# GpSimd's pooling mixer in half-size instructions, two buffers for its split products, and subtractions moved from GpSimd to VectorE

**Profiler page.** The page is one execution under the profiler, slowest core; times in us unless marked ns, Lnnn a source line. Parts: engine busy times, 40 slices in busy tenths (PEclk is TensorE's granted clock), DMA queues, the critical chain, the costliest instruction groups (busy, mean ns, idle before and its releaser), DMA issues.

```text
span 1315.5 us, 21778 instructions
## 1 busy us (share of the span) xinstructions
PE 1261.0 (96%) x7739; PEld 1156.9 (88%) x7739; DVE 1035.2 (79%) x1506; ACT 592.9 (45%) x1029; POOL 668.4 (51%) x503
## 2 busy tenths in 40 slices
PE   6999999999998899989999999999999999999996
PEld 2589999999987778888999999999999988888885
DVE  6455899894567688879887878787875779888898
ACT  5732224545445734555444444444443455345430
POOL 1001999744343011329888888788877874200011
PEclk9999999999999999999999999999999999999999
DMA  9532332473225532203363535444543679945892
GB/s 359 157 88 84 90 94 67 136 240 81 81 81 192 192 113 97 80 33 106 99 204 129 175 120 196 137 160 141 179 147 133 199 238 366 355 134 188 293 322 108
DMA packets 164851, 210.28 MB, mean 160 GB/s; under 512 B 10567, under 2 KB 102819, under 8 KB 164515
## 3 DMA queue, kind: packets, MB, share of 16 engines
q1 hardware_dynamic: 164286, 204.47, 47.4%
q0 software_dynamic: 288, 4.72, 0.9%
q10 hardware_dynamic: 197, 0.06, 0.0%
HBM read 161.49 MB, written 47.72 MB: 159 GB/s over the span
## 4 chain that ended last, share of the span: by engine, by line
PE 51%; POOL 2%; DVE 1%; issue 1%; ACT 0%; POOLq 0%
PE ps L1609 11%; PE ps L1607 11%; PE ps L1608 11%; PE ps L1640 6%; PE ps L1642 6%; PE ps L1641 6%; POOL tlo L2264 0%; POOL ulo L2264 0%; POOL xlo L2264 0%; POOL dwlo L2264 0%; POOL xwlo L2264 0%; PE ps L1166 0%; POOL wsum L2465 0%; DVE z L3275 0%; DVE z L3274 0%
## 5 line engine op out<-in xcount | busy, mean ns | idle before, releaser
L3089 DVE SCALAR_TENSOR_TENSOR ps<-gs,taps,ps 128x945 f32<-128x945 f32 (+2 forms) x176 | 215.7, 1226 | 10.0 <-ACT ps L2042 4.6
L2407 POOL TENSOR_TENSOR rstd<-mv,neghalf 128x1 f32<-128x1 f32 x27 | 25.1, 928 | 258.2 <-DVE mv L3266 156.9
L1259 PE MATMUL ps<-h1hi,whi 128*128 128x384 f32 x432 | 152.9, 354 | 2.7 <-DVE wlo L2603 2.7
L1259 PE MATMUL ps<-h1lo,whi 128*128 128x384 f32 x432 | 145.2, 336 | 0.0
L1259 PE MATMUL ps<-h1hi,wlo 128*128 128x384 f32 x432 | 145.1, 336 | 0.0
L1640 PE MATMUL ps<-dwhi,uhi 128*128 128x512 f32 x290 | 113.1, 390 | 1.3 <-POOL dwlo L2264 1.3
L1642 PE MATMUL ps<-dwhi,ulo 128*128 128x512 f32 x290 | 112.9, 389 | 0.0
L1641 PE MATMUL ps<-dwlo,uhi 128*128 128x512 f32 x290 | 112.8, 389 | 0.0
L1607 PE MATMUL ps<-thi,xhi 128*128 128x288 f32 x320 | 94.3, 295 | 2.0 <-issue 1.1
L2264 POOL TENSOR_TENSOR wlo<-raw,whi 128x512 fp32r<-128x512 f32 x44 | 61.9, 1408 | 65.4 <-ACT whi L1712 29.7
L1609 PE MATMUL ps<-thi,wlo 128*128 128x288 f32 x320 | 94.4, 295 | 0.0
(11 more groups left out here) (444 smaller groups left out, 3998.8 us busy)
## 6 DMA issues: line engine op xcount, KB each, us to landing
raw<-in_w_up SPq DMA_DIRECT2D x78, 256.0 KB, 4.7
u_rows<-val SPq DMA_DIRECT2D x22, 576.0 KB, 2.9
adaw<-in_w_ada SPq DMA_DIRECT2D x24, 512.0 KB, 4.0
st<-in_w_down SPq DMA_DIRECT2D x22, 512.0 KB, 4.3
t_rows<-st SPq DMA_DIRECT2D x11, 1024.0 KB, 4.6
raw<-in_w_in SPq DMA_DIRECT2D x40, 256.0 KB, 4.4
w_raw<-in_w_down SPq DMA_DIRECT2D x33, 256.0 KB, 5.3
v_raw<-u_rows SPq DMA_DIRECT2D x33, 256.0 KB, 4.8
```

Source lines behind the costliest of these rows:

```text
L1259: last = mm(ps[:, bank, 0:GN], a[:, n % 2, k * P:(k + 1) * P], b[:, kk, grp(g)], start=(kk == 0 and a is whi and b is h1hi), stop=(kk == K ...
L2407: tt(rstd[:, j % 4, :], mv[:, j % 4, 1:2], neghalf[:, 0, :], ALU.pow).then_inc(rstd_ready, 1)
L3089: step(stt(a3[:, ro, co], g3[:, ri, ci], taps[:, tap:tap + 1], a3[:, ro, co], ALU.mult, ALU.add), 2 + m)
```

**Starting point.**

- median of 3 runs: 1315.87 us (1314.62 to 1321.92)
- the profiled execution: 1317.26 us, its span 1315.5 us
- TensorE matmuls: 1261.0 us busy (96% of the span)
- VectorE: 1035.2 us busy (79%)
- ScalarE: 592.9 us busy (45%)
- GpSimd: 668.4 us busy (51%)
- granted TensorE clock, whole span: 0.994 of full speed

**Task.**

```python
proj = h @ p['w_in']                       # 2576 columns: pooling 512, q, k, v, o 512 each, gates
xp = proj[..., :o1]

def pool_mixer(xp, w_pool, pool_scale):    # windows 2, 4, 8, 16
    for gi, win in enumerate(POOL_WINDOWS):
        xg = grp[..., gi, :]
        outs.append(window_mean(window_mean(xg, win, 1), win, 2) - xg)
    y = jnp.stack(outs, axis=-2)
    y = jnp.einsum('brwgc,gcd->brwgd', y, w_pool)
    return y.reshape(B, R * W, POOL_W) * pool_scale

ada = jax.nn.silu(cond) @ p['w_ada'] + p['b_ada']
mix = jnp.concatenate([pool_out, ml_out], axis=-1) @ p['w_out']
```

**Change tried.**

1. In the mixer, each addition, product and difference over the latent tokens becomes two instructions over half of the rows or columns (`in_two`); the short ones over the context stay whole.
2. The split pooled products have two buffers (`pohi`, `polo`) in place of three, used in turn, none of them in `poolA` or `poolB`.
3. The low parts of the pooled products (`po_lo`, twelve of 128x384) and of the weights of units 28 to 31 (`lo`, 128x512) go from GpSimd to VectorE.
4. `ADA_UNITS` is set anew: units 15 to 23 hold 16 accumulation steps in place of 6, units 24 to 30 hold 8 in place of 18.

```diff
-U_LO = 28
+U_LO = 32
 ADA_FIRST = 8
-ADA_UNITS = {4: 2, 6: 2, 7: 1, 8: 1, 9: 2, 10: 2, 11: 1, 12: 2, 13: 1, 14: 2, 15: 1, 16: 2, 17: 1, 18: 1, 19: 1,
-             24: 2, 25: 3, 26: 3, 27: 3, 28: 3, 29: 3, 30: 1}
+ADA_UNITS = {4: 2, 6: 2, 7: 1, 8: 1, 9: 2, 10: 2, 11: 1, 12: 2, 13: 1, 14: 2, 15: 3, 16: 2, 17: 2, 18: 1, 19: 2,
+             20: 1, 21: 2, 22: 1, 23: 2, 24: 1, 25: 2, 26: 1, 27: 1, 28: 1, 29: 1, 30: 1}
...
-        pohi = [place(f"pohi{r}", [P, GN], at, F32R) for r, at in enumerate((past_graw, past_graw + 4 * GN, hacc_at))]
-        polo = [place(f"polo{r}", [P, GN], at, F32R) for r, at in enumerate((hacc_at + 16384, M0 - 4 * GN, hacc_at + 4 * GN))]
+        pohi = [place(f"pohi{r}", [P, GN], at, F32R) for r, at in enumerate((past_graw, past_graw + 4 * GN))]
+        polo = [place(f"polo{r}", [P, GN], at, F32R) for r, at in enumerate((hacc_at + 16384, M0 - 4 * GN))]
...
             def po_evac(j):
                 act.wait_ge(pe_pool, j + 1)
-                g, r = j // 3, j % 3
+                g, r = j // 3, j % 2
                 if j >= 2:
                     act.wait_ge(polo_ready, j - 1)
                 fn(po[j % 2][:, :], pool_bank(j), ACT.Copy, scale=colv[:, V_PS + g:V_PS + g + 1]).then_inc(po_ready, 1)
                 act.wait_ge(po_ready, j + 1)
-                if j == 2:
-                    act.wait_ge(pool_y, 4)
-                elif j >= 3:
-                    act.wait_ge(po_out[r], 32 * g)
+                if j >= 2:
+                    act.wait_ge(po_out[r], 32 * (j // 2))
                 fn(pohi[r][:, :], po[j % 2][:, :], ACT.Copy).then_inc(pohi_ready, 1)
...
+                def in_two(out, x, y, op):
+                    half = out.shape[1] // 2
+                    tt(out[:, 0:half], x[:, 0:half], y[:, 0:half], op)
+                    return tt(out[:, half:], x[:, half:], y[:, half:], op)
...
-                            link(tt(grid(b, -ext, n_r), grid(a, -ext - far, n_r), grid(a, far - ext, n_r), ALU.add))
+                            link(in_two(grid(b, -ext, n_r), grid(a, -ext - far, n_r), grid(a, far - ext, n_r), ALU.add))
...
-                link(tt(mid, res, bc(invt[:, g, 0:GRID_H].unsqueeze(2), [P, GRID_H, GRID_W]), ALU.mult))
-                link(tt(res, mid, bc(invt[:, g, GRID_H:GRID_H + GRID_W].unsqueeze(1), [P, GRID_H, GRID_W]), ALU.mult))
+                link(in_two(mid, res, bc(invt[:, g, 0:GRID_H].unsqueeze(2), [P, GRID_H, GRID_W]), ALU.mult))
+                link(in_two(res, mid, bc(invt[:, g, GRID_H:GRID_H + GRID_W].unsqueeze(1), [P, GRID_H, GRID_W]), ALU.mult))
...
-                link(tt(xl, res, xl, ALU.subtract))
+                link(in_two(xl, res, xl, ALU.subtract))
...
             for n in range(POOL_FIRST, 2 * NPROJ):
-                if POOL_FIRST < n <= POOL_LAST:
-                    po_lo(2 * (n - POOL_FIRST) - 1)
-                if POOL_FIRST <= n < POOL_LAST:
-                    po_lo(2 * (n - POOL_FIRST))
                 if n + 2 >= U_LO:
                     lo(n + 2)
...
+            def po_lo(j):
+                r = j % 2
+                dve.wait_ge(pohi_ready, j + 1)
+                if j >= 2:
+                    dve.wait_ge(po_out[r], 32 * (j // 2))
+                tt(polo[r][:, :], po[r][:, :], pohi[r][:, :].bitcast(F32), ALU.subtract).then_inc(polo_ready, 1)
...
+                if POOL_FIRST < n <= POOL_LAST:
+                    po_lo(2 * (n - POOL_FIRST) - 1)
+                if POOL_FIRST <= n < POOL_LAST:
+                    po_lo(2 * (n - POOL_FIRST))
                 if n + 2 < U_LO:
                     lo(n + 2)
```

More of the change, by code:

```diff
@@ L465, in layer @@
         u_in, UI_0 = ada1_in[0:4], [16 * len(range(b, N_LOAD1, ADA1_RING)) for b in range(4)]
-        w_in_, WI_0 = ada1_in[4:6] + po_out[1:3], [16 * len(range(b, N_LOAD1, ADA1_RING)) for b in (4, 5)] + 2 * [32 * H]
-        v_in, VI_0 = ada_in + [x_in[0], po_out[0]], 2 * [16 * N_ADA2 * KT // 4] + [16 * (NT // 3), 32 * H]
+        w_in_, WI_0 = ada1_in[4:6] + po_out[1:3], [16 * len(range(b, N_LOAD1, ADA1_RING)) for b in (4, 5)] + [32 * 6, 0]
+        v_in, VI_0 = ada_in + [x_in[0], po_out[0]], 2 * [16 * N_ADA2 * KT // 4] + [16 * (NT // 3), 32 * 6]
         d_in, DI_0 = qa_in + dm_in[1], 2 * [16 * LT] + 2 * [16 * (NT // 2)]
@@ L750, in spill_pool @@
                 nonlocal po_n
-                g, r = po_n // 3, po_n % 3
+                g, part, r = po_n // 3, po_n % 3, po_n % 2
                 sp.wait_ge(pohi_ready, po_n + 1)
-                sp.dma_start(pool_out[0, :, g, grp(r)], pohi[r][:, :].bitcast(F32)).then_inc(po_out[r], 16)
+                sp.dma_start(pool_out[0, :, g, grp(part)], pohi[r][:, :].bitcast(F32)).then_inc(po_out[r], 16)
                 sp.wait_ge(polo_ready, po_n + 1)
-                sp.dma_start(pool_out[1, :, g, grp(r)], polo[r][:, :].bitcast(F32)).then_inc(po_out[r], 16)
+                sp.dma_start(pool_out[1, :, g, grp(part)], polo[r][:, :].bitcast(F32)).then_inc(po_out[r], 16)
                 po_n += 1
@@ L2303, in _ @@
                     nc.gpsimd.tensor_copy(centre(b)[:, 0:1, :], as_rows(xg[:, 0:GRID_W]))
-                    link(tt(centre(b)[:, 1:, :], as_rows(xg[:, 0:LAT - GRID_W]), as_rows(xg[:, GRID_W:LAT]), ALU.add))
+                    link(in_two(centre(b)[:, 1:, :], as_rows(xg[:, 0:LAT - GRID_W]), as_rows(xg[:, GRID_W:LAT]), ALU.add))
                 else:
@@ L2311, in _ @@
                     nc.gpsimd.tensor_copy(grid(b, GRID_H, 1), xg[:, LAT - GRID_W:LAT])
-                    link(tt(grid(b, 1, GRID_H - 1), xg[:, 0:LAT - GRID_W], xg[:, GRID_W:LAT], ALU.add))
+                    link(in_two(grid(b, 1, GRID_H - 1), xg[:, 0:LAT - GRID_W], xg[:, GRID_W:LAT], ALU.add))
                     for lv in range(2, steps + 1):
@@ L2318, in _ @@
                         if lv < steps:
-                            link(tt(grid(b, -ext, n_r), grid(a, -ext - far, n_r), grid(a, far - ext, n_r), ALU.add))
+                            link(in_two(grid(b, -ext, n_r), grid(a, -ext - far, n_r), grid(a, far - ext, n_r), ALU.add))
                         else:
                             link(nc.gpsimd.memset(b[:, 0:nlat + PADC], 0.0))
-                            link(tt(centre(b), as_rows(grid(a, -far, GRID_H)), as_rows(grid(a, far, GRID_H)), ALU.add))
+                            link(in_two(centre(b), as_rows(grid(a, -far, GRID_H)), as_rows(grid(a, far, GRID_H)), ALU.add))
                 link(nc.gpsimd.tensor_copy(padded(b)[1][:, 8:8 + CTX], xg[:, LAT:T]))
@@ L2330, in _ @@
                     for dst, src, n_c in ((bl, al, GRID_W + 2 * ext), (bctx, ac, CTX + 2 * ext)):
-                        link(tt(dst[..., at:at + n_c], src[..., at - back:at - back + n_c],
-                                src[..., at + ahead:at + ahead + n_c], ALU.add))
+                        form = in_two if dst is bl else tt
+                        link(form(dst[..., at:at + n_c], src[..., at - back:at - back + n_c],
+                                  src[..., at + ahead:at + ahead + n_c], ALU.add))
                     a, b = b, a
@@ L2383, in _ @@
                 if s == LT - 1:
-                    for r in range(3):
-                        pool.wait_ge(po_out[r], 32 * 4)
+                    for r in range(2):
+                        pool.wait_ge(po_out[r], 32 * 6)
                     pool.wait_ge(pe_unit, U_OUT - 1)
@@ L2839, in num_evac @@
                 if s == 0 and d == 0:
-                    for r in range(3):
-                        dve.wait_ge(po_out[r], 32 * 4)
+                    for r in range(2):
+                        dve.wait_ge(po_out[r], 32 * 6)
                 for pair in range(2):
```

**Estimate beforehand.** The prediction took TensorE to set the time where the change acts (88.2 of 90 us busy, 180 to 270). From 1316 us it took 4 us of gain and added 2 us of new late waits: 1314 us, range 1306 to 1324.

**After the run.** The kernel needs nearly the same time, 0.37% more.

| | before | after |
|---|---|---|
| median of 16 runs each | 1318.79 us | 1323.09 us |
| ratio | | 1.0037, 95% interval 1.0024 to 1.0050 |
| span of the profiled execution | 1315.5 us | 1318.6 us |
| unit 4's first matmul to the scan's first matmul | 211.45 us | 216.01 us |
| the mixer's last instruction ends at | 241.75 us | 257.52 us |

The kernel is slower: the medians lie 4.3 us apart, and the ratio of 1.0037 stands for 4.9 us. The two profiled executions show 4.6 us before the scan begins; behind that they differ by 1.5 us the other way, with stretches of lower granted clock at other places. So the stretch up to the scan's start is the one to read.

The account below looks back on a forecast made before the run.

Parts of the forecast that it names:

- 4 us of gain: On the path to the end: 1.8 us of TensorE stalls removed and perhaps 2 us more in matmuls spread thin.
- the stalls of 1.8 us that the change removes: TensorE's idle time from 180 to 270 us, most of it one 1.49 us wait for a weight's low part.
- GpSimd holds VectorE up, and halves shorten the hold: VectorE accumulations beside GpSimd additions average 1.39 us, about 0.6 alone; halved additions should let one VectorE instruction in sooner.
- the mixer ends later, and TensorE does not miss it: GpSimd's mixer ends 10 to 20 us later; new buffers allow it, the last group being wanted near 260 us.
- shorter holds of the instructions already there pay for most of that: VectorE, units 15 to 23: added accumulations cost 12 to 18 us against some 6 us idle; shorter holds mostly pay.
- about 2 us of new late waits: On the path to the end, new late waits add about 2 us.
- 2 us more in matmuls spread thin: On the path to the end, perhaps 2 us gained from matmuls spread thin, besides the 1.8 us of stalls.
- The slower case: VectorE some 10 us behind in units 15 to 23, TensorE waiting: about 1325 us; chance of slower 0.26.
- a wait for the mixer's last group: In the slower case, TensorE waits for low parts and then for the last pooling group; about 1325 us.

**Why the prediction was wrong.**

The prediction was 1314 us, no change by half a per cent, as 4 us of gain less 2 us of new waits. The measured 1323.09 lies within the range of 1306 to 1324 and within half a per cent, but on the slower side: 1.0037 with an interval that excludes 1. That the time fell in the range is owed to its width. Of the 9.1 us between the two, 2.8 us come from the kernel before, which measured 1318.79 us over 16 runs where the sum began at 1316; the other 6.3 us are a forecast gain of 2 us against a measured loss of 4.3 us.

**The main cause.** Ten more accumulation steps (twenty VectorE instructions) in units 15 to 23 fill VectorE: from 173 to 257 us it is busy for 83.3 of 84 us, against 77.5 before, and it never waits. It then makes unit 23's low part 2.92 us late; TensorE runs its next matmuls at half clock, some 1.5 us more; and a pooled product 1.63 us late follows, since the low part that frees its buffer is now VectorE's and stands behind a convolution. Less the stalls of 1.8 us that the change removes, that is 4.2 of the 4.6 us by which the scan begins later. With the steps put back alone the kernel took 1.0015 of the time before; with the steps put back and that one pooled low part made ahead of the convolution, 0.9992 (0.9978 to 1.0007). So these two undo the whole loss; how it divides between them is open, since the interval of 1.0015 (1.0001 to 1.0030) overlaps both that of 1.0037 (1.0024 to 1.0050) and that of 0.9992. The kernel at 0.9992 still has the halves, the two buffers and the moved subtractions, so together these cost no time once the two are mended; no run took the two buffers or the moved subtractions back alone. The order alone is not the cause: with the steps left in place and unit 23's low part moved into the convolution, a wait of 2.93 us stood at unit 24 and the time was 1.0038, and with the pooled low part moved ahead as well it was 1.0038 again. Moving three of the ten steps to later units was not enough either (1.0045, VectorE busy for 82.3 of 84 us).

**Right: GpSimd holds VectorE up, and halves shorten the hold.** The accumulations into `aacc_side` fell from a mean of 1.39 to 1.03 us; with the mixer whole again and nothing else put back they were at 1.36 us, and the kernel took 1.0116 of the time before. The Trainium skill, in "SBUF — State Buffer", section "SBUF: two separate sides", says that the port pair that GpSimd shares with VectorE is locked for a whole instruction and not split, for a VectorE instruction with two inputs in SBUF against a GpSimd one that reads SBUF; the trace before agrees, where two accumulations took 4.64 us and ended 1.21 us after a GpSimd addition of 4.02 us.

**Right: the mixer ends later, and TensorE does not miss it.** I said 10 to 20 us; it was 15.8 (241.75 to 257.52). No matmul waited for the mixer. But its lateness mattered in a way that I left out: the second convolution on VectorE now meets the mixer's widest sums (896 and 768 columns a half) and takes 9.82 us, against 7.42 before, while the first one, which met them before, fell from 8.98 to 6.28 us.

**Wrong: "shorter holds of the instructions already there pay for most of that".** This is the step that failed. I let the twenty added instructions cost 12 to 18 us, against 6 us of idle time, and left the rest to the payback. The accumulations of units 15 to 23 took 23.0 us before (12 instructions, 1.92 us each) and 41.0 after (32, at 1.28 us each and not 0.6 to 0.9). At these means the twelve that were there paid back 7.7 us and the twenty added cost 25.6 us, so 18 us more with the shorter holds counted in. The first four convolutions, the next biggest item, fell only from 28.3 to 27.5 us together. The idle time was spent and VectorE fell behind.

**Wrong: "about 2 us of new late waits".** They were 4.6 us, and the clock behind the longest took about 1.5 us, a term that the sum did not have. Also, the "2 us more in matmuls spread thin" did not exist: the matmul counts of the windows from 210 us on were lower mainly because pooled products stood between the groups, and not because TensorE idled; the two steps around such a product took 0.53 and 0.48 us in place of 0.173 each, and from 240 to 270 us TensorE had no idle time at all.

**The other side was named, in part.** The slower case had VectorE behind in units 15 to 23 and TensorE waiting for low parts, as it came; I gave it 1325 us but a slower kernel only a chance of 0.26, and I expected a wait for the mixer's last group where the wait was for a buffer.

**What to carry to other kernels.**

When an engine feeds a saturated one through an in-order queue, count its idle time in that stretch before giving it more: at 77 of 84 us busy there was room for 6 us, and not for 18. A wait then stands at whichever item comes next, so moving one item ahead only shifts it; test that with one moved instruction before rebuilding an order, and mend the order once there is slack. Price an added instruction by the mean of the stretch where it will run, holds included, and not by its time alone.

**What the runs showed of the hardware that was not expected.**

Behind a wait of 2.92 us of a TensorE that was otherwise busy, its matmuls started every 0.32 us in place of 0.173, for nine of them, though no operand was late any more, and the granted clock of that stretch is 0.50:

```profile
224.40:227.50 3.10, 3.01 (x9) 3.01 (x10) 3.06 (x5) 0.64 (x1) 3.02 (x3) 0.50 0.23 22
```

The same was seen with the steps put back, where sixteen small matmuls of two columns follow the wait of 2.92 us (0.50 from 248.8 to 258.2 us), and behind two waits of 2.15 and 1.57 us close together; it was not seen behind the waits of 1.49 us before and 1.63 us after the change. A long wait just ahead is not needed, though: with unit 23's low part moved into the convolution, TensorE fell to 0.50 a second time, with no idle time over 0.1 us in the seven us ahead but with the sixteen small matmuls there, from 246.1 to 248.0 us. The same sixteen, from 244.7 us in the changed kernel, had no such stretch behind them. What decides it is not shown here.

```profile
248.40:251.40 3.00, 3.00 (x11) 3.00 (x10) 3.00 (x3) 0.00 (x0) 2.92 (x3) 0.50 1.03 356
```

The Trainium skill, in "TensorE: Matmul & The Clock Gate", section "Part 1: The HAM clock gate (the "warmup" mystery)", gives 1.2 and 2.4 GHz as the two levels between which that clock changes; by that figure I estimate 384 columns at 1.2 GHz at 0.32 us, so the trace agrees on the lower one. In the changed kernel the wait of 2.92 us thus cost about 1.5 us more than its own length.
